# Local attention in slots of one query block, with two exponentials a step, and head norms moved behind the local steps

**Profiler page.** One profiled execution on the slowest core, in us unless ns is written; L12 is line 12 of the kernel. 1 busy time (PEld: TensorE's weight loads), 2 busy tenths in 40 slices (PEclk: granted clock), 3 DMA queues, 4 the chain that ended last, 5 costly groups with the idle time before them and its releaser, 6 DMA issues.

```text
span 3221.4 us, 76829 instructions; the slowest of 8 cores (3210.6 to 3221.4 us)
## 1 busy us (share of the span) xinstructions
PE 2864.9 (89%) x30560; PEld 1838.0 (57%) x30560; DVE 1256.8 (39%) x2458; ACT 2379.2 (74%) x2303; POOL 322.7 (10%) x408
## 2 busy tenths in 40 slices
PE   6669989889898989879999999999999889889885
PEld 6545555555555556546665665655665555555552
DVE  0022444453534344453445444255222443142344
ACT  0037877878787878768887888877888777868882
POOL 3020001000011000120011111011000000020011
PEclk9889999999999999999999999999999999989998
DMA  9466225132333223233244333343532122142222
GB/s 236 52 160 120 82 75 127 33 83 63 86 81 83 81 77 78 45 134 114 108 126 133 114 114 108 126 129 124 125 117 61 68 81 69 49 153 68 71 71 94
DMA packets 123452, 315.80 MB, mean 98 GB/s; under 512 B 46048, under 2 KB 72032, under 8 KB 101216
## 3 DMA queue, kind: packets, MB, share of 16 engines
q1 hardware_dynamic: 72160, 272.07, 24.1%
q0 software_dynamic: 50944, 38.81, 9.7%
HBM read 286.72 MB, written 62.92 MB: 109 GB/s over the span
## 4 chain that ended last, share of the span: by engine, by line
PE 67%; ACT 10%; issue 8%; DVE 7%; DMA 1%; POOL 0%; DVEq 0%; ACTq 0%; POOLq 0%; SPq 0%
PE ps_psB L1096 25%; PE ps_psA L1057 15%; PE ps_psC L1130 8%; ACT sb_PT L1211 7%; PE ps_psC L1139 6%; PE ps_psC L1167 5%; PE ps_psC L684 5%; ACT sb_PT L1209 2%; DVE sb_PT L1312 1%; ACT sb_PT L1199 1%; DVE sb_PT L1299 1%; DMA sb_WX<-w_in 1%; DVE sb_PT L1330 1%; PE ps_psC L1148 1%; PE ps_psA L1046 1%
## 5 line engine op out<-in xcount | busy, mean ns | idle before, releaser
L1096 PE MATMUL ps_psB<-sb_VA,sb_PT 128*128 128x129 bf16 x16384 | 1109.0, 221 | 17.7 <-DVE sb_PT L1330 13.6
L1096 PEld LDWEIGHTS ps_psB<-sb_VA,sb_PT 128*128 128x128 bf16 x16384 | 937.1, 98 | 302.0 <-issue 294.5
L1209 ACT ACTIVATE sb_PT<-ps_psA,sb_cfar 128x1024 bf16<-128x1024 f32 x640 | 712.9, 1114 | 252.8 <-PE ps_psA L1057 249.8
L1057 PE MATMUL ps_psA<-sb_QT,sb_KT 64*128 64x512 bf16 x4096 | 703.1, 383 | 108.3 <-ACT sb_PT L1211 88.3
L1211 ACT ACTIVATE sb_PT<-ps_psA,sb_cfar 128x1024 bf16<-128x1024 f32 x640 | 710.8, 1111 | 0.0
L1209 ACT ACTIVATE sb_PT<-ps_psA,sb_farS 128x1024 bf16<-128x1024 f32 x384 | 427.9, 1114 | 158.8 <-PE ps_psA L1057 158.3
L1057 PEld LDWEIGHTS ps_psA<-sb_QT,sb_KT 64*128 64x128 bf16 x4096 | 201.9, 93 | 540.9 <-issue 478.6
L1211 ACT ACTIVATE sb_PT<-ps_psA,sb_farS 128x1024 bf16<-128x1024 f32 x384 | 426.0, 1109 | 0.0
L1199 ACT ACTIVATE sb_PT<-ps_psA 128x1536 bf16<-128x1536 f32 (+1 forms) x96 | 137.6, 1433 | 127.4 <-PE ps_psA L1046 127.4
L1139 PE MATMUL ps_psC<-sb_UR,sb_WX 128*128 128x512 bf16 (+1 forms) x880 | 217.7, 378 | 13.2 <-DVE sb_GT L1259 4.3
L1130 PE MATMUL ps_psC<-sb_UR,sb_Wqg 128*128 128x512 bf16 x752 | 197.9, 389 | 16.1 <-DVE sb_QT L1252 14.4
(11 more groups left out here) (113 smaller groups left out, 2173.2 us busy)
## 6 DMA issues: line engine op xcount, KB each, us to landing
sb_UR<-uts SPq DMA_DIRECT2D x89, 1024.0 KB, 4.9
sb_UR<-utp SPq DMA_DIRECT2D x49, 1024.0 KB, 4.9
sb_XBF<-xs POOLq DMA_DIRECT2D x64, 256.0 KB, 9.2
uts<-sb_UR SPq DMA_DIRECT2D x16, 1024.0 KB, 8.1
sb_Z<-xp SPq DMA_DIRECT2D x32, 512.0 KB, 5.9
yp<-sb_Z SPq DMA_DIRECT2D x32, 512.0 KB, 3.0
sb_WA<-w_ada SPq DMA_DIRECT2D x8, 1536.0 KB, 17.0
ot<-sb_OS SPq DMA_DIRECT2D x96, 128.0 KB, 1.7
```

Source lines behind the costliest of these rows:

```text
L1057: ins = pe.matmul(out=psA[:, s * 1024 + m * 512:s * 1024 + (m + 1) * 512], lhsT=KT[m * 64:(m + 1) * 64, pos * 128:(pos + 1) * 128], rhs=QT ...
L1096: ins = pe.matmul(out=psB[:, o:o + 129], lhsT=PT[n % 2][:, c0:c0 + 128], rhs=VA[:, pos * 130:pos * 130 + 129], start=(st.first and s == 0 ...
L1209: act.activation(out=PT[n % 2][:, 0:1024], in_=psA[:, 0:1024], func=AF.Exp, bias=bias).then_inc(S['xa'], 1)
```

**Timings so far.**

- runs, us: 3223.97, 3229.14, 3472.84; median 3229.14
- the profiled execution, us: 3222.94; span of its slowest core 3221.4
- spans of the 8 cores, us: 3210.6 to 3221.4, granted clock 0.974 to 0.977
- busy, share of the span: PE 89%, PEld 57%, DVE 39%, ACT 74%, POOL 10%
- chain that ended last: PE 67%, ACT 10%, issue 8%, DVE 7%, DMA 1%

**Reference program.**

```python
u = x * (1.0 + scale[:, None]) + shift[:, None]
qa, ka, va, ga, qb, kb, vb, gb = jnp.split(u @ w_in, SPLIT_OFFSETS, axis=-1)
oa = window_gqa(qa, ka, va, sink, rel_bias) * jax.nn.silu(ga)
ob = diff_attention(qb, kb, vb, lq1, lk1, lq2, lk2, subln_w, rel_bias, lambda_init) * jax.nn.silu(gb)
h = jnp.concatenate([oa, ob], axis=-1) @ w_out
return layer_norm(ALPHA * x + gate[:, None] * h, ln_g, ln_b)
...
# window_gqa: a query block of 128 sees its own block of keys and the two beside it
logits = jnp.einsum('bnqhgd,bnkhd->bnhgqk', qb, kw) * (HEAD_DIM ** -0.5)
logits = jnp.where(valid, logits + bias, NEG_INF)
p = e / (jnp.sum(e, -1, keepdims=True) + jnp.exp(s - m))
...
# diff_attention: two maps a head, all keys
p = jax.nn.softmax(logits + bias[None, :, None], axis=-1)
w = p[:, :, 0] - lam * p[:, :, 1]
...
o = rms_norm(o, subln_w) * (1.0 - lambda_init)
```

**Change tried.**

1. A local step's slot now holds one query block for both heads (3 key blocks, at the edges 2, of 128 columns each), where it held one head for two query blocks. Logits are up to 12 matmuls of 128 columns where they were up to 8 of 256 or 128. There are two exponentials a step, one per slot, and a multiplication behind each (with an edge block apart in two cases), where there was one exponential and two or three multiplications.
2. Local steps signal `qa`/`qb` and `xa`/`xb` per slot like main steps; `nm` now counts each multiplied slot, and the products of a slot wait for that slot alone. The first products of a group wait for the copy of the accumulators bank by bank.
3. Where a group is followed by a local segment, all stages of its head norm but the copy are moved eight steps back, GpSimd's root with them, and the transpose of the normed head (`OT`) stands at step 17 of the segment where it stood at step 9.

```diff
--- before.py
+++ after.py
@@ -90,19 +90,13 @@
     return 'S'
 
 
-def local_cols(p, t, e):
-
-    lo = p == 1 or t > 0 or e > 0
-    hi = p == 1 or t < 7 or e < 1
-    out = [(2 * e + 2, 0, 2 * e, 2), (2 * e + 1, 256, 2 * e, 2)]
-    col = 512
-    if hi:
-        out.append((2 * e + 3, col, 2 * e + 1, 1))
-        col += 128
-    if lo:
-        out.append((2 * e, col, 2 * e, 1))
-        col += 128
-    return out, col
+def local_cols(p, t, qb):
+
+
+    lo = p == 1 or t > 0 or qb > 0
+    hi = p == 1 or t < 7 or qb < 3
+    blocks = ([qb + 2] if hi else []) + [qb + 1] + ([qb] if lo else [])
+    return [(jb, 128 * k) for k, jb in enumerate(blocks)], 128 * len(blocks), 0 if hi else 128
 
 
 class Plan:
@@ -156,6 +150,7 @@
             if ph > 0 or t > 0:
                 units.append(Unit('OT', parts=1, p=(ph - (t == 0)) // 4, h=(ph - (t == 0)) % 4,
                                   c=t - 1 if t else NTILE[(ph - 1) // 4] - 1, late=9))
+                ot = units[0]
             last = t == NTILE[p] - 1
             nph = ph + 1
             if p == 0 and h < 3:
@@ -220,6 +215,8 @@
                         units += kv(1, h + 1, c)
                 elif t > 0:
                     units += row(1, 4, 14)
+            if local is not None:
+                ot.late = 17
             segs.append((ph, p, h, t, local, units))
     tail = [Unit('OT', parts=1, p=1, h=3, c=3)] + row(1, 4)
     return segs, tail
@@ -264,7 +261,7 @@
 def spread(units, s0, n, filler):
 
 
-    late = [u for u in units if u.late]
+    late = sorted([u for u in units if u.late], key=lambda u: u.late)
     queue = [(u, k) for u in units if u.late == 0 for k in range(u.parts)]
     pace = sum(u.parts for u in units) / (n - 1.0)
     credit = 0.0
@@ -286,10 +283,11 @@
 
     T = Plan()
     N, K = P.n, P.n + TAIL
-    T.main, T.near = [0] * (N + 1), [0] * (N + 1)
+    T.near = [0] * (N + 1)
     for n, st in enumerate(P.steps):
-        T.main[n + 1] = T.main[n] + (st.kind == 'main')
-        T.near[n + 1] = T.near[n] + st.near
+        st.mult = [st.kind == 'loc' or near_of(st.p, st.t, 2 * st.g + s) is not None for s in range(2)]
+        st.nm = [T.near[n] + sum(st.mult[:s + 1]) if st.mult[s] else 0 for s in range(2)]
+        T.near[n + 1] = T.near[n] + sum(st.mult)
     T.done_at = [[] for _ in range(K + 1)]
     for u in P.units:
         T.done_at[u.done].append(u)
@@ -299,6 +297,9 @@
     for n, st in enumerate(P.steps):
         if st.kind == 'main':
             T.last_step[st.gi] = n
+
+
+    T.shift = [8 if s + 1 < N and P.steps[s + 1].kind == 'loc' else 0 for s in T.last_step]
 
     def blocks(u):
         if u.kind in ('K', 'V'):
...
@@ -504,7 +511,7 @@
         sp(b.done + 4, 'zs', k, a)
         pool(b.done + 1, 'lnroot', k)
     for gi in range(len(P.groups)):
-        pool(T.last_step[gi] + 6, 'hroot', gi)
+        pool(T.last_step[gi] + 6 + T.shift[gi], 'hroot', gi)
     T.eb_at = {}
     for ph in range(1, 8):
         g = [gi for gi, q in enumerate(P.groups) if q[0] == ph][0]
@@ -518,7 +525,7 @@
     T.norm_at = {}
     for gi, s in enumerate(T.last_step):
         for k in range(8):
-            T.norm_at[s + 1 + k] = (gi, k)
+            T.norm_at[s + 1 + k + (T.shift[gi] if k else 0)] = (gi, k)
     T.row_at = {}
     for k, (a, b) in enumerate(T.rows):
         T.row_at.setdefault(b.done + 2, []).append((k, 0))
@@ -1038,63 +1045,58 @@
                 st = steps[n]
                 W.wait_ge('fe', st.q_idx)
                 W.wait_ge('fe', st.k_idx)
-                W.wait_ge('xa', n)
-                if st.kind == 'loc':
-                    W.wait_ge('xb', T.main[n])
-                    for (jb, col, qb, cnt), pos in zip(st.cols, st.blk):
-                        for u in range(2):
-                            ins = pe.matmul(out=psA[:, u * 1024 + col:u * 1024 + col + cnt * 128],
-                                            lhsT=LK[u * 64:(u + 1) * 64, pos * 128:(pos + 1) * 128],
-                                            rhs=QAT[u * 64:(u + 1) * 64, st.c * 512 + qb * 128:st.c * 512 + (qb + cnt) * 128],
-                                            start=True, stop=True)
-                    ins.then_inc(S['qa'], 1)
-                    return
-                for s in range(2):
-                    if s == 1:
-                        W.wait_ge('xb', T.main[n])
-                    pos = ring_pos(st.p, st.h, 2 * st.g + s)
-                    for m in range(2):
-                        ins = pe.matmul(out=psA[:, s * 1024 + m * 512:s * 1024 + (m + 1) * 512],
-                                        lhsT=KT[m * 64:(m + 1) * 64, pos * 128:(pos + 1) * 128],
-                                        rhs=QT[st.gi % 2][m * 64:(m + 1) * 64, :], start=True, stop=True)
-                    ins.then_inc(S['qa' if s == 0 else 'qb'], 1)
+                for x in range(2):
+                    W.wait_ge('xa' if x == 0 else 'xb', n)
+                    if st.kind == 'loc':
+                        qb, places, width, strip = st.slots[x]
+                        for jb, col, pos in places:
+                            for u in range(2):
+                                o = x * 1024 + u * 512 + col
+                                ins = pe.matmul(out=psA[:, o:o + 128], lhsT=LK[u * 64:(u + 1) * 64, pos * 128:(pos + 1) * 128],
+                                                rhs=QAT[u * 64:(u + 1) * 64, st.c * 512 + qb * 128:st.c * 512 + (qb + 1) * 128],
+                                                start=True, stop=True)
+                    else:
+                        pos = ring_pos(st.p, st.h, 2 * st.g + x)
+                        for m in range(2):
+                            ins = pe.matmul(out=psA[:, x * 1024 + m * 512:x * 1024 + (m + 1) * 512],
+                                            lhsT=KT[m * 64:(m + 1) * 64, pos * 128:(pos + 1) * 128],
+                                            rhs=QT[st.gi % 2][m * 64:(m + 1) * 64, :], start=True, stop=True)
+                    ins.then_inc(S['qa' if x == 0 else 'qb'], 1)
 
             def products(n):
 
                 st = steps[n]
                 W.wait_ge('fe', st.v_idx)
-                W.wait_ge('xa', n + 1)
-                W.wait_ge('nm', T.near[n + 1] if st.near else 0)
-                if st.kind == 'loc':
-                    g = T.groups_before[n]
-                    W.wait_ge('ae', 3 * g)
-                    W.wait_ge('lw', T.locs[n] - 2)
-                    bank = (st.l % 3) * 512
-                    started = False
-                    for (jb, col, qb, cnt), pos in zip(st.cols, st.blk):
-                        for u in range(2):
-                            for i in range(cnt):
-                                o = bank + u * 132 + (qb + i - 2 * st.e) * 66
-                                ins = pe.matmul(out=psB[:, o:o + 65],
-                                                lhsT=PT[n % 2][:, u * 1024 + col + i * 128:u * 1024 + col + (i + 1) * 128],
+                for x in range(2):
+                    W.wait_ge('xa' if x == 0 else 'xb', n + 1)
+                    W.wait_ge('nm', st.nm[x])
+                    if st.kind == 'loc':
+                        bank = st.l % 3
+                        if x == 0:
+                            g = T.groups_before[n]
+                            W.wait_ge('ae', 3 * g - 2 + bank if g else 0)
+                            W.wait_ge('lw', T.locs[n] - 2)
+                        qb, places, width, strip = st.slots[x]
+                        for k, (jb, col, pos) in enumerate(places):
+                            for u in range(2):
+                                o = bank * 512 + u * 132 + x * 66
+                                c0 = x * 1024 + u * 512 + col
+                                ins = pe.matmul(out=psB[:, o:o + 65], lhsT=PT[n % 2][:, c0:c0 + 128],
                                                 rhs=LV[:, pos * 132 + u * 66:pos * 132 + u * 66 + 65],
-                                                start=not started, stop=True, skip_group_check=True)
-                                started = True
-                    ins.then_inc(S['pv'], 1)
-                    return
-                if st.first:
-                    W.wait_ge('ae', 3 * st.gi)
-                    W.wait_ge('lw', T.locs[n])
-                for s in range(2):
-                    if s == 1:
-                        W.wait_ge('xb', T.main[n + 1])
-                    pos = ring_pos(st.p, st.h, 2 * st.g + s)
+                                                start=(x == 0 and k == 0 and u == 0), stop=True, skip_group_check=True)
+                        continue
+                    if st.first and x == 0:
+                        W.wait_ge('lw', T.locs[n])
+                    pos = ring_pos(st.p, st.h, 2 * st.g + x)
                     for m in range(2):
                         for qb in range(4):
+                            a = m * 4 + qb
+                            if st.first and x == 0 and st.gi and a % 3 == 0:
```

(85 more changed lines are left out.)

**Outcome.** Run time went down by 1.7%.

| | before | after |
|---|---|---|
| median of runs, us | 3227.82 | 3173.07 |
| ratio, after to before | | 0.9833, 95% interval 0.9814 to 0.9852 |
| profiled: spans of the 8 cores, us | 3210.6 to 3221.4 | 3161.2 to 3169.6 |
| granted clock of the cores | 0.974 to 0.977 | 0.977 to 0.980 |

The kernel became 54 us, 1.7%, faster.

A forecast was written before the change was run, and what follows sets the result against it. Ordinary steps were taken as TensorE-bound, local segments as holding idle TensorE time, mostly from VectorE running late. Terms -40 - 8 + 10 + 4 = -34 us gave 3195 us, 8 times in 10 between 3168 and 3226.

The forecast's parts named there:

- ordinary steps are bound by TensorE, local segments are not: Ordinary steps: TensorE busy 75.33 of 80 us; first local segment: 14.77 of 21.20, about 6.4 us idle.
- the idle time there comes mostly from the norm on VectorE: Local segments: norm operations between mask multiplications delay QT's eviction, TensorE waits 2.17 us; four or five 0.68 us operations leave.
- 3.3 us off each segment, less 10 us for four more logits matmuls a step: Local segments: 40 us saved in twelve; added matmuls cost about 0.1 us a step, 10 us over 96 steps.
- the extra start on ScalarE, 0.2 us a step, is off the path: Local steps: a second ScalarE start adds 0.2 us each, without cost to the total since ScalarE is not full.
- 8 us at near and first pairs of main steps: Near and first pairs: half of TensorE's 13.6 us wait for near multiplications, plus a little at accumulator copies, saves 8 us.
- 4 us lost to the norms, which now fall among ordinary steps: Ordinary steps: the moved norm may delay near multiplications, adding 4 us.
- The way to the other side: Full steps: norm, late transposes and second multiplication hold up evictions, some 3 us a segment, giving 3245 us; no separate chance.

**Why the prediction was right, and where it was wrong.**

The forecast was 3195 us, 34 us less, range 3168 to 3226; measured were 3173.07 us against 3227.82, 54 us less (ratio 0.9833, 0.9814 to 0.9852). Direction and place were right, the size was too small, and the norm on VectorE was taken for most of the cause where it was about half.

**The main cause.** The gain lies in the 96 local steps, the twelve segments of local attention. They went from 273.1 to 233.8 us (medians of 8 cores, cut at the starts of the exponentials), 39.3 of the 50.7 us by which the median span fell (3216.6 to 3165.9). Two parts of the change make it, of about the same size, and each is worth more with the other: the overlap of the two slots of a step, and the head norm's move out of the segment. With the same operations but each local step in lockstep (logits, exponentials, multiplications and products waiting for the whole step) the local steps took 255.8 us, so with the norms already away the overlap is worth 22.0. With the norms put back they took 252.8 us, so with the overlap in place the move is worth 19.0. Taken from cores with TensorE's granted clock at 1.00, in the fourth segment, which took 17.53 us after the change, the two are 1.79 and 1.95 us; the whole change took 3.05 us off it, the move alone 0.94, all but the move 1.10.

The overlap in turn has two halves. With the multiplications held until the second exponential is over, and the products waiting for both multiplications, the fourth segment took 1.09 us more at that clock, and the local steps 14.6 more in sum (248.4). With the logits waiting for both exponentials of the step before, and the first exponential for the logits of both slots, the fourth segment took 0.78 us more, 9 us over twelve; the sum (235.6 us, 1.8 more) hides most of this, since in that execution 63 of 96 segments had a granted clock of 1.00 and in the changed kernel's 36. The timeline shows why the multiplications matter: TensorE's next piece of filler (projections and other work between the steps) needs the one bank `psC`, the copy of its last content out of it, the eviction, stands behind the step's multiplications in VectorE's program, and the products need the multiplied exponentials. In the changed kernel the eviction started 2.09 us after the step's first exponential, with the multiplications late 2.56. TensorE waited 2.17 us for one such eviction before and 1.35 with the norms alone moved; after the change it waited 1.14, and 1.60 with the multiplications late (these two are shown some 0.2 us long, as one matmul has no record).

**Step: ordinary steps are bound by TensorE, local segments are not.** Right. TensorE is busy 75.98 of 80 us in ordinary steps after the change too; in the local segments its idle time fell from 88 to 48 us on the slowest cores (87 to 52 as a mean of all cores), and the rest of the kernel moved by less than 12 us.

**Step: the idle time there comes mostly from the norm on VectorE.** Right for the row that it was read from, too strong for the whole. TensorE waited 2.17 us for an eviction that stood behind a norm operation of 0.68 us; with the norms alone moved it waited 1.35 us there, and 2.17 again with the norms put back into the changed kernel. But with the norms alone moved the kernel took 3209.81 us, by its ratio 12 us less than before (0.9963, 0.9950 to 0.9976), and the local steps 261.1, 12.0 less, although VectorE's busy time in the segments fell from about 233 to 194 us. With the rest of the change and the norms left in place the local steps took 252.8, 20.3 less. The parts reinforce each other (12.0 + 20.3 = 32.3, together 39.3). What the step left out is that every step also had a serial run of one exponential (1.45 us), two or three multiplications (about 1.1 us) and the eviction, and that TensorE's next logits waited for the one exponential too.

**Step: 3.3 us off each segment, less 10 us for four more logits matmuls a step.** The first figure came close, in part by luck, as it was not worked out from any of the waits named beside it. The second was mis-sized, had no row behind it, and is the largest single miss of the sum. Net of everything, the segments gave 39.3 us in twelve, 3.3 each, where the sum had 40 - 10 = 30. The twelve matmuls of 128 columns took 0.51 us, the eight of 256 and 128 also 0.51. The number of columns, 1536, had not changed; the price was put on the number of instructions. The Trainium skill, TensorE: Matmul & The Clock Gate, Part 3: Packing small matmuls, says that matmuls of small contraction depth in different row groups run side by side. The trace agrees: pairs of heads on 64 rows each start 3 to 4 ns apart, and a pair of 128 columns follows the last after some 56 ns, which leaves six pairs and one 216 ns tail in 0.51 us.

**Step: the extra start on ScalarE, 0.2 us a step, is off the path.** It is cheaper than that; whether it is off the path no run tests alone. ScalarE's busy time in the segments rose from 142.65 to 146.89 us of 227.60, 0.04 us a step: the two exponentials of 0.81 us overlap at their ends and take 1.50 us together, the single one took 1.45. At 0.05 us a step it could cost 5 us at most.

**Step: 8 us at near and first pairs of main steps.** Right. TensorE's idle time for near multiplications fell from 13.6 to 2.8 us, and main steps of groups without local ones took 2.9 + 5.3 = 8.2 us less in their first ten. With the coarse waits put back, 7.0 of these returned.

**Step: 4 us lost to the norms, which now fall among ordinary steps.** In sum this loss did not come: the third to tenth main step behind a segment took 2.7 us more, the later ones 2.9 us less, possibly since the transpose behind the norm moved as well; no run tests that.

**The way to the other side** was norms, late transposes and the second multiplication holding up full steps, some 3 us a segment, with 3245 us. Its own 3 us a segment, 36 us in twelve, would take the forecast's 3195 only to 3231; the rest of the 3245 has no working. It did not come: main steps behind a segment took 0.5 us less in sum (-0.3 + 2.7 - 2.9).

So of the 20 us between -34 and -54, 9.3 lie in the local segments, where the matmuls were charged, and 4.5 in the norms' term. The remaining 6 us lie in small differences of other stages, setup among them (-1.4, in unchanged code), and between the slowest core and the median one; they have no proven cause here.

**What to carry to other kernels.**

When an engine's program interleaves two jobs, such as multiplications and evictions, look at the serial run from the last input of the first job to the end of the second, and not at the engine's busy time alone: here 38 us less work on VectorE gave 12 us by itself, and 19.0 us once the steps overlapped. Split a step so that the next engine can start on the first half, and undo each hand-over alone to see what it is worth: here both the early multiplications (1.09 us a segment) and the early logits and exponentials (0.78 us) counted. Before a difference of a few us is read, compare stretches at the same granted clock; over all clocks the second of these looked like nothing. Replacing matmuls of 256 columns by twice as many of 128 cost nothing here, where the sum of columns stayed the same.

**What the runs showed of the hardware.**

A small VectorE operation took nine times its usual time while GpSimd multiplied. In the last segment of the kernel before, a product of 128x4 took 2.17 us (0.23 in the first segment), next to a GpSimd multiplication of 2.34:

```profile
2824.24 2.34 POOL L1008 TENSOR_TENSOR sb_WX<-sb_XBF,sb_OTL 128x1024 bf16<-128x1024 f32 x1 [85.84 <-DMA sb_XBF<-w_out]
2824.44 2.17 DVE L1371 TENSOR_SCALAR sb_rec<-sb_rec,sb_neglam 128x4 f32<-128x4 f32 x1
...
2829.60 2.25 DVE L1376 TENSOR_TENSOR sb_OC<-sb_OA,sb_rec 128x512 f32<-128x512 f32 x1
2831.78 2.83 DVE L1299 TENSOR_TENSOR sb_PT<-sb_PT,sb_EW 128x1024 bf16<-128x1024 bf16 x1
```

The norm's product of 0.68 us took 2.25 and the multiplication of 0.68 took 2.83 under the next GpSimd operations. The two segments that meet these GpSimd operations took 57.5 us together before and 50.2 after (medians); how much of the 7.3 us is the collision was not measured apart. The Trainium skill, GPSIMD Engine Reference, 1. Specifications, says that GpSimd shares its SBUF interfaces with VectorE and contends with instructions of two SBUF inputs or in a two-port mode. These rows agree with it: the multiplications of 2.25 and 2.83 us have two inputs in SBUF, while a 128x256 operation that reads one of its inputs from PSUM kept its 0.42 us at 2829.26, with GpSimd busy from 2828.96.

TensorE's clock fell from its higher level (2.4 GHz) to the lower one (1.2 GHz) for a time in stretches where TensorE had waited. In the first segment of the kernel before the mean granted clock was 0.92, and behind a wait of 1.38 us four matmuls of 512 columns took 1.60 us, where they take 1.04:

```profile
423.31 1.60 PE L1130 MATMUL ps_psC<-sb_UR,sb_Wkv 128*128 128x512 bf16 x4 [1.38 <-DVE sb_GT L1259]
```

Among the first seven segments of the kernel before, those with a granted clock of 0.85 took 22.1 to 22.4 us and those with 1.00 took 20.6 to 20.7; in the kernel after, those with 0.91 took 18.7 to 19.0 us and those with 1.00 took 17.2 to 17.8. So a part of what a wait costs comes as slower matmuls behind it, 1.3 to 1.4 us a segment at 0.91. The gaps need not be long: in the fourth segment of the kernel before, on core 4, none of TensorE's waits was over 1.6 us, and the mean granted clock was 0.85. Which segments run slower changes from core to core and from execution to execution, as the counts of 36 and 55 of 96 segments at 1.00 show in two kernels with the same local steps.
